# Four down-projection groups by seven block products instead of eight

## The diff under test

Groups 0 and 1 of the first and the third feed-forward layer (`FAST_LAYERS`, `FAST_GROUPS`) do their down projection in four steps, one for two output slices. Both output slices, the even and odd hidden slices and the two halves of the tokens make a 2x2 by 2x2 block product, done with seven products (Strassen's method in Winograd's form) of 4 blocks by half of the tokens. VectorE makes four weight sums per step (`weight_sums`) from the raw halves, and splits two of the seven chunks (`sum_low`); GpSimd splits five. VectorE also makes three sums of hidden slices for each pair of them, and splits them (`even_forms`, `odd_forms`). Two intermediate products are copied from PSUM by ScalarE (`keep`), and VectorE does five additions per step where it did two (`products_taken`). The weight ring is cut into eight chunks of 128x512 in these groups, seven used per step. Column blocks of the stream are laid out anew on the host.

```diff
+FAST_LAYERS = (0, 2)
+FAST_GROUPS = (0, 1)
+FAST_PAIRS = KD // 2
+def down_phases():
+    found = {}
+    for layer, (j, tl, T, g0) in enumerate(((J_F0, TL_F0, T1, G_F0), (J_F1, TL_F1, T2, G_F1), (J_F2, TL_F2, T2, G_F2))):
+        for n, g in enumerate(GROUPS):
+            j, tl = j + 2 * g, tl + 2 * g
+            if layer in FAST_LAYERS and n in FAST_GROUPS:
+                found[layer, n] = Down(len(found), j, tl, T, g0)
+            j, tl, g0 = j + KD, tl + KD, g0 + g
+    return found
+DOWNS = down_phases()
+C_A11, C_S1, C_S2, C_A12, C_S3, C_S4, C_A22 = range(7)
+CHUNK = HW // 2
+SUM_AT = {C_S3: 0, C_S1: 1, C_S2: 2, C_S4: 3}
+RAW_AT = {C_A12: 0, C_A11: 1, C_A22: 2}
+SUM_STEP = {C_S3: 1, C_S1: 1, C_S2: 2, C_S4: 3}
+CHUNK_ORDER = [(0, C_A11), (0, C_S1), (1, C_A11), (0, C_S2), (0, C_A12), (0, C_S3), (0, C_S4)]
+CHUNK_ORDER += [(p, c) for p in range(1, FAST_PAIRS) for c in range(C_A22) if (p, c) not in CHUNK_ORDER]
+def ring(j):
+    return (j + 2 * len([d for d in DOWNS.values() if d.j < j])) % 4
+def chunk_slot(d, p, c):
+    return (2 * ring(d.j) + 7 * p + c) % 8
+def after_down(j):
+    return j - KD in [d.j for d in DOWNS.values()]
...
+        sums_w = carve(2 * 4 * CHUNK).rearrange("p (b c n) -> p b c n", b=2, c=4)
+        hid_even = carve(3 * (T1 // 2))
+        forms = carve(3 * (T1 // 2))
+        carve(-(scratch_at // 4 + at[0]) % 8)
+        form_at = scratch_at + 4 * at[0]
+        carve(2 * 4 * 3 * (T1 // 2))
+        form_hi, form_lo = [nc.alloc_sbuf_tensor_at(f"form_{part}", [P, 4, 3, T1 // 2], F32R,
+                                                    offset=form_at + n * 4 * 12 * (T1 // 2))
+                            for n, part in enumerate(("hi", "lo"))]
+        w_flat = w_raw[:, :, :].rearrange("p a n -> p (a n)")
+        chunks_hi = w_hi[:, :, :].rearrange("p a (b n) -> p (a b) n", b=2)
+        chunks_lo = w_lo[:, :, :].rearrange("p a (b n) -> p (a b) n", b=2)
...
+        def used_at(d, p, c):
+            if c == C_A22:
+                return half_done, d.j + 2 * p + 2
+            return chunk_used, 24 * d.s + CHUNK_ORDER.index((p, c)) + 1
+        def free_at(d, n):
+            return used_at(d, *divmod(n - 8, 7)) if n >= 8 else (half_done, d.j - 3 + n // 2)
...
+        def pair_banks(p):
+            return 2 * (p % 2), 2 * (p % 2) + 1, 4 + p % 2
+        def kept(d, p, n):
+            H = d.T // 2
+            return sq[:, p % 2, n * H:(n + 1) * H]
...
+            def lo_chunk(d, p, c):
+                pool.wait_ge(*hi_at(d, p, c))
+                if c == C_A22:
+                    pool.wait_ge(sum_step, 12 * d.s + 3 * p + 3)
+                src, slot = chunk_source(d, p, c), chunk_slot(d, p, c)
+                for n in range(0, CHUNK, CHUNK // 2):
+                    cols = slice(n, n + CHUNK // 2)
+                    last = nc.gpsimd.tensor_tensor(chunks_lo[:, slot, cols], src[:, cols],
+                                                   chunks_hi[:, slot, cols].bitcast(F32), ALU.subtract)
+                last.then_inc(*((lo_ready, 2) if c == C_A22 else (chunk_lo, 1)))
...
-                lo_part(j)
+            begun = 4
+            for d in DOWNS.values():
+                lo_parts(begun, d.j)
+                for p in range(FAST_PAIRS):
+                    for c in (C_A11, C_A12, C_S3, C_S4, C_A22):
+                        lo_chunk(d, p, c)
+                begun = d.j + KD + 4
+                for j in range(d.j + KD, begun):
+                    lo_part(j, 0, False)
+            lo_parts(begun, HALVES)
             pool.wait_ge(gained, 2)
...
+            def form(d, c, q):
+                H = d.T // 2
+                if c in (C_S2, C_S3, C_A22):
+                    n = (C_S2, C_S3, C_A22).index(c)
+                    return form_hi[:, q, n, 0:H], form_lo[:, q, n, 0:H]
+                k = 2 * q + (1 if c in (C_A12, C_S4) else 0)
+                cols = slice(H, 2 * H) if c in (C_S1, C_S4) else slice(0, H)
+                return g_hi[:, k, cols], g_lo[:, k, cols]
+            def product(d, p, c, q0=0, q1=4):
+                a, b, cc = pair_banks(p)
+                bank = {C_A12: a, C_S1: b, C_S4: b}[c] if c in (C_A12, C_S1, C_S4) else cc
+                if not q0:
+                    pe.wait_ge(*lo_at(d, p, c))
+                    if c == C_A11 and p > 1:
+                        pe.wait_ge(tile_taken, d.tl + 2 * p - 2)
+                    if c == C_S1:
+                        pe.wait_ge(tile_taken, d.tl + (2 * p - 2 if p > 1 else p - 1))
+                    if c == C_S2:
+                        pe.wait_ge(u_copied, 8 * d.s + 2 * p + 1)
+                    if c == C_S3:
+                        pe.wait_ge(u_copied, 8 * d.s + 2 * p + 2)
+                    if c == C_S4:
+                        pe.wait_ge(post_step, 16 * d.s + 4 * p + 1)
+                    if c == C_A22:
+                        pe.wait_ge(post_step, 16 * d.s + 4 * p + 3)
+                opens = c in (C_A11, C_S1, C_A12)
+                out_ap, slot = ps[:, bank, 0:d.T // 2], chunk_slot(d, p, c)
+                for q in range(q0, q1):
+                    if p == 0:
+                        if c in (C_S2, C_S3, C_A22):
+                            pe.wait_ge(form_ready, 4 * d.s + q + 1)
+                        else:
+                            pe.wait_ge(g_ready, d.g0 + 2 * q + (2 if c in (C_A12, C_S4) else 1))
+                    xh, xl = form(d, c, q)
+                    wh, wl = chunks_hi[:, slot, q * P:q * P + P], chunks_lo[:, slot, q * P:q * P + P]
+                    nc.tensor.matmul(out_ap, wh, xh, start=opens and q == 0, stop=False, skip_group_check=True)
+                    nc.tensor.matmul(out_ap, wh, xl, start=False, stop=False, skip_group_check=True)
+                    last = nc.tensor.matmul(out_ap, wl, xh, start=False, stop=q == 3, skip_group_check=True)
+                if q1 == 4:
+                    last.then_inc(*((half_done, 2) if c == C_A22 else (chunk_used, 1)))
+            def down(d):
+                product(d, 0, C_A11), product(d, 0, C_S1), product(d, 1, C_A11)
+                product(d, 0, C_S2, 0, 3), product(d, 0, C_A12, 0, 3)
+                product(d, 0, C_S2, 3), product(d, 0, C_A12, 3)
+                product(d, 0, C_S3), product(d, 0, C_S4), product(d, 0, C_A22)
+                for p in range(1, FAST_PAIRS):
+                    for c in range(1 if p == 1 else 0, 7):
+                        product(d, p, c)
...
+            def weight_sums(d, p):
+                j, b = d.j + 2 * p, p % 2
+                dve.wait_ge(*raw_loaded_at(j))
+                dve.wait_ge(*raw_loaded_at(j + 1))
+                wait(dve, chunk_lo, 16 * d.s + 4 * (p - 1))
+                a11, a12, a21 = raw_chunk(d, p, 1), raw_chunk(d, p, 0), raw_chunk(d, p, 3)
+                at_ = HW * (j % 4) + CHUNK
+                a11_a22 = w_flat[:, at_:at_ + 2 * CHUNK].rearrange("p (a n) -> p a n", a=2)
+                V.tensor_tensor(sums_w[:, b, 0:2, :], a21.unsqueeze(1).to_broadcast([P, 2, CHUNK]), a11_a22,
+                                ALU.subtract).then_inc(sum_step, 1)
+                dve.wait_ge(sum_step, 12 * d.s + 3 * p + 1)
+                V.tensor_tensor(sums_w[:, b, 2, :], a11, sums_w[:, b, 1, :], ALU.subtract).then_inc(sum_step, 1)
+                dve.wait_ge(sum_step, 12 * d.s + 3 * p + 2)
+                V.tensor_tensor(sums_w[:, b, 3, :], a12, sums_w[:, b, 2, :], ALU.subtract).then_inc(sum_step, 1)
+            def sum_low(d, p, c):
+                slot = chunk_slot(d, p, c)
+                dve.wait_ge(*hi_at(d, p, c))
+                V.tensor_tensor(chunks_lo[:, slot, :], chunk_source(d, p, c), chunks_hi[:, slot, :].bitcast(F32),
+                                ALU.subtract).then_inc(chunk_lo_dve, 1)
+            def products_taken(d, p):
+                H, steps = d.T // 2, 16 * d.s + 4 * p
+                a, b, cc = pair_banks(p)
+                upper, lower = h[:, 2 * p, tok(d.T)], h[:, 2 * p + 1, T1 - d.T:T1 - H]
+                last = h[:, 2 * p + 1, T1 - H:T1]
+                if 0 < p < FAST_PAIRS - 1:
+                    weight_sums(d, p + 1)
+                dve.wait_ge(*used_at(d, p, C_S1))
+                V.tensor_tensor(last, ps[:, b, 0:H], last, ALU.add).then_inc(post_step, 1)
+                if p + 1 < FAST_PAIRS:
+                    sum_low(d, p + 1, C_S1), sum_low(d, p + 1, C_S2)
+                dve.wait_ge(u_copied, 8 * d.s + 2 * p + 2)
+                V.tensor_tensor(upper, upper, sq[:, p % 2, 0:2 * H], ALU.add).then_inc(post_step, 1)
+                dve.wait_ge(*used_at(d, p, C_S3))
+                dve.wait_ge(post_step, steps + 1)
+                V.tensor_tensor(last, ps[:, cc, 0:H], last, ALU.add).then_inc(post_step, 1)
+                dve.wait_ge(*used_at(d, p, C_S4))
+                dve.wait_ge(post_step, steps + 2)
+                upper = upper.rearrange("p (c n) -> p c n", c=2)
+                V.tensor_tensor(upper, ps[:, a:a + 2, 0:H], upper, ALU.add).then_inc(post_step, 1)
```

(172 more changed lines are left out.)

56 lines of the change are left out of this document (43 added, 13 removed).

## The program it belongs to

```python
def conv_ffn(h, g_norm, w_in, conv_w, conv_b, w_out):
    xn = rms_norm(h, g_norm)
    a, b = jnp.split(xn @ w_in, 2, axis=-1)          # D_FF = 2816 each
    ap = jnp.pad(a, ((0, 0), (CONV_W - 1, 0), (0, 0)))
    a_conv = conv_b
    for j in range(CONV_W):                           # 3 taps
        a_conv = a_conv + ap[:, j:j + L] * conv_w[j]
    return h + (jax.nn.silu(a_conv) * b) @ w_out

...
    u = rmsnorm(x, norm_ffn_w[l])                     # second block
    up, gate = jnp.split(u @ w_ffn_up[l], 2, axis=-1)
    a = causal_dwconv(up, ffn_conv_w[l], ffn_conv_b[l])
    x = x + (jax.nn.silu(a) * gate) @ w_ffn_down[l]
```

## The kernel as it stood

| | |
|---|---|
| time, median of 3 | 2064.89 us (2064.86 to 2065.51) |
| span of the profiled execution | 2063.2 us |
| TensorE (PE) busy | 2048.2 us, 99% of the span |
| weight loads (PEld) | 1802.8 us, 87% |
| VectorE (DVE) | 1078.0 us, 52% |
| ScalarE (ACT) | 790.7 us, 38% |
| GpSimd (POOL) | 1091.1 us, 53% |
| chain of waits | PE 97%, DVE 2%, ACT 1% |
| mean granted TensorE clock | 0.999 of full speed (2.4 GHz) |

### Profiler output for the unedited kernel

The page is one execution under the profiler, slowest core; times in us unless marked ns, Lnnn a source line. Parts: engine busy times, 40 slices in busy tenths (PEclk is TensorE's granted clock), DMA queues, the critical chain, the costliest instruction groups (busy, mean ns, idle before and its releaser), DMA issues.

```text
span 2063.2 us, 36600 instructions
## 1 busy us (share of the span) xinstructions
PE 2048.2 (99%) x12896; PEld 1802.8 (87%) x12896; DVE 1078.0 (52%) x1869; ACT 790.7 (38%) x1319; POOL 1091.1 (53%) x1347
## 2 busy tenths in 40 slices
PE   9999999999999999999999999999999999999998
PEld 8899899999999988899888898777788888888887
DVE  7777755324236768855544246865512455334154
ACT  5444534322223477624323224444422234223133
POOL 6444356555556622146655557744445556655555
PEclk9999999999999999999999999999999999999999
DMA  5222223323323301122323323322233223323322
GB/s 186 79 75 73 63 82 97 101 82 100 92 83 100 104 32 42 32 88 92 95 90 101 98 86 102 103 82 82 82 92 103 82 89 105 102 82 102 100 84 82
DMA packets 51962, 182.78 MB, mean 89 GB/s; under 512 B 5648, under 2 KB 7824, under 8 KB 51856
## 3 DMA queue, kind: packets, MB, share of 16 engines
q1 hardware_dynamic: 50304, 178.87, 27.9%
q10 hardware_dynamic: 1552, 2.42, 0.4%
HBM read 179.17 MB, written 2.10 MB: 88 GB/s over the span
## 4 chain that ended last, share of the span: by engine, by line
PE 97%; DVE 2%; ACT 1%; issue 0%; DVEq 0%; ACTq 0%
PE ps L645 29%; PE ps L646 29%; PE ps L647 29%; PE ps L961 2%; PE ps L978 1%; PE ps L871 1%; PE ps L971 1%; PE ps L902 1%; PE ps L886 1%; PE ps L716 1%; PE ps L972 0%; PE ps L904 0%; PE ps L1186 0%; PE ps L1172 0%; PE ps L812 0%; PE ps L841 0%
## 5 line engine op out<-in xcount | busy, mean ns | idle before, releaser
L607 POOL TENSOR_TENSOR w_lo<-w_raw,w_hi 128x256 fp32r<-128x256 f32 x1332 | 1081.7, 846 | 949.7 <-ACT w_hi L1897 949.5
L645 PE MATMUL ps<-x_hi,w_hi 128*128 128x264 f32 (+2 forms) x2504 | 823.1, 329 | 0.0
L646 PE MATMUL ps<-x_lo,w_hi 128*128 128x264 f32 (+2 forms) x2504 | 813.6, 325 | 0.0
L647 PE MATMUL ps<-x_hi,w_lo 128*128 128x264 f32 (+2 forms) x2504 | 812.3, 324 | 0.0
L645 PEld LDWEIGHTS ps<-x_hi,w_hi 128*128 128x128 f32 x2504 | 471.3, 188 | 50.0 <-issue 5.4
L646 PEld LDWEIGHTS ps<-x_lo,w_hi 128*128 128x128 f32 x2504 | 470.8, 188 | 42.3 <-issue 0.2
L647 PEld LDWEIGHTS ps<-x_hi,w_lo 128*128 128x128 f32 x2504 | 471.4, 188 | 39.6
L1897 ACT ACTIVATE w_hi<-w_raw 128x1024 fp32r<-128x1024 f32 x333 | 348.8, 1051 | 281.0 <-PE ps L647 275.6
L645 PE MATMUL ps<-g_hi,w_hi 128*128 128x264 f32 (+3 forms) x1160 | 381.2, 329 | 1.0 <-DVE g_lo L1556 1.0
L646 PE MATMUL ps<-g_lo,w_hi 128*128 128x264 f32 (+3 forms) x1160 | 379.8, 327 | 0.0
L647 PE MATMUL ps<-g_hi,w_lo 128*128 128x264 f32 (+3 forms) x1160 | 379.1, 327 | 0.0
(11 more groups left out here) (241 smaller groups left out, 1744.8 us busy)
## 6 DMA issues: line engine op xcount, KB each, us to landing
w_raw<-stream SPq DMA_DIRECT2D x334, 512.0 KB, 3.5
h<-x_t SPq DMA_DIRECT2D x4, 528.0 KB, 7.0
out_t<-h SPq DMA_DIRECT2D x6, 256.0 KB, 2.2
scratch<-rotary_tables ACTq DMA_DIRECT2D x4, 264.0 KB, 6.0
out_t<-h ACTq DMA_DIRECT2D x2, 256.0 KB, 2.3
par<-params ACTq DMA_DIRECT2D x1, 342.0 KB, 5.1
scratch<-positions ACTq DMA_DIRECT2D x1, 256.0 KB, 2.7
cst<-shape_constants ACTq DMA_DIRECT2D x1, 193.0 KB, 6.0
```

What stands on the lines that cost most here:

```text
L607: last = nc.gpsimd.tensor_tensor(w_lo[:, j % 4, cols], w_raw[:, j % 4, cols], w_hi[:, j % 4, cols].bitcast(F32), ALU.subtract)
L645: nc.tensor.matmul(out_ap, w_hi[:, s, c], xh[:, k, cols], start=first, stop=False)
L646: nc.tensor.matmul(out_ap, w_hi[:, s, c], xl[:, k, cols], start=False, stop=False)
L647: return nc.tensor.matmul(out_ap, w_lo[:, s, c], xh[:, k, cols], start=False, stop=last)
```

## Timing with the edit

The kernel now needs 1.1% more time.

| | before | after |
|---|---|---|
| median | 2064.92 us | 2088.33 us (2087.33 to 2089.12, 4 runs) |
| ratio to before | | 1.0113, 95% interval 1.0098 to 1.0127 |
| span of the profiled execution | 2063.2 us | 2087.0 us |
| PE busy, matmuls | 2048.2 us, 12896 | 2039.8 us, 13088 |
| DVE busy | 1078.0 us | 1257.5 us |

The account below looks back on a forecast made before the run. TensorE was taken to bound the kernel wherever the change acts. Saving 21 us of matmuls and adding 3 us of waits per group, 12 in all, gave 2064.9 - 21 + 12 = 2056 us, range 2047 to 2064.

Parts of the forecast that it names:

- The saving: Changed down projections: fewer TensorE matmuls save 5.8 us per 528-token group and 4.7 per 512-token group, 21 us in all.
- the middle of a group: Within a changed group, GpSimd, VectorE and ScalarE fit inside TensorE's step of 10 us, so it should run without waits.
- GpSimd's ten splits of a step: Within a changed group, GpSimd splits five chunks a step at 0.69 us per 256 columns, 6.9 us against TensorE's 10.
- The way to the other side: Contention stretches GpSimd's splits: 1.5 us in 16 steps on top of the 12, ending at 2080 us; slower overall given 0.08.
- The start of a group: First products of each changed group: waits for GpSimd and VectorE add 3 us per group, 12 us in all.
- this wait and its chain: Group start: GpSimd's four splits end 5 to 6 us after the last up tile; third product waits 2 to 3 us.
- VectorE's forms: Group start: three forms and their parts end 8 to 10 us after the last up tile, adding up to 2 us.

Follow-up runs that it names:

- the run that was to bring it forward: Weight sums of steps 0 and 1 made earlier on VectorE, against the changed kernel with its GpSimd order kept; 2096.59 us, 1.0153 of before.

## Review

### Why the prediction was wrong

**The main cause.** The seven products did save what they should, but each of the four changed groups lost 10.9 us in the first two of its four steps, most of it at its third product. The down projections took 182.5 us before and 204.4 after; at the pace of their own later steps they would take 160.9. So 21.6 us were gained and 43.5 lost. The up projections in front of them cost 2.3 more. Of the 43.5, 25.3 us are four waits of 6.3 us of the third product for GpSimd, and 8.4 us are the TensorE clock at half after these waits. The remaining 9.8 are smaller gaps. The profile names 3.6 of them: the last product of the second step waits there for VectorE to add that step's fifth product. To the others it gives no engine. With only the order of GpSimd's and ScalarE's first chunks changed, all work alike, the kernel took 2073.5 us and not 2088.3, 14.8 less. With unused matmuls put into the wait instead, so that the clock stayed full, it took 2080.5 us.

**The saving was right.** I had taken 5.8 us for a group of 528 tokens and 4.7 for one of 512, 21 in all; the later steps give 21.6. That the middle of a group would run without waits held but for the one at the end of the second step: 14 products in 20.43 us are 0.1216 us a matmul. The reason that I gave for it did not hold. I had put GpSimd's ten splits of a step at 6.9 us, and they took 9.8 us, against 9.9 to 10.2 us of a TensorE step, so it was a near thing. The way to the other side that I had named was that VectorE's added work stretches these splits until every step waits, 2080 us. The splits were stretched, but the steps did not wait, so that its number lies near the result is chance.

**The start of a group was mis-sized, and that turned the sign.** The prediction had this wait and its chain (last SiLU, two sums rounded, four chunks split in a row, the third product behind them). It put the wait at 2 to 3 us, with up to 2 more for VectorE's forms (the sums of hidden slices and their splits), and took 3 us per group, 12 in all. It was 43.5: the wait was 6.3 us a group, the half clock 2.1 and the smaller gaps 2.4. Three things were left out or sized wrongly:

- VectorE's lateness reached the SiLU. I took its end from the profile before, 387.57 us, though the change puts the forms of the earlier slices and the weight sums in front of it on VectorE. It ended at 389.90, 2.3 us later.
- A split of GpSimd took 0.98 us per 256 columns there, where I had taken 0.7 to 0.8, and so 7.85 us for four chunks and not 5.6 to 6.4. Over all four groups the median for those with `w_raw` as source is 1.18 us, against 0.74 for the same operation in the kernel before; for those with a weight sum as source it is 0.64. The length goes with what VectorE does beside it. The 8 splits of `w_raw` with no VectorE operation beside them that reads both inputs from SBUF (or one for under 5% of their time) have a median of 0.74 us, and the 48 with such operations for over 95% of their time have 1.19. For the splits of sums these medians are 0.64 (40 splits) and 1.03 (8), and in the kernel before 0.74 (796) and 1.19 (60). The Trainium skill (SBUF — State Buffer, Who interferes with whom) says that such a VectorE instruction contends with a GpSimd one that reads SBUF. The trace agrees in these lengths, and no run here took VectorE's work away to show it.
- The clock. The prediction had none of it. In the first group TensorE ran at 2.4 GHz and stood still from 392.1 to 398.4 us. The granted clock fell to 1.2 GHz at 394.1 and was back at 404.3, so that 27 matmuls were done in the 5.9 us after the wait. With idle time filled by 48 matmuls that nobody reads, the clock stayed full, 45 were done in the same 5.9 us, and the kernel took 2080.5 us. The Trainium skill (TensorE: Matmul & The Clock Gate, HAM oscillation — how this bites in real kernels) tells of a kernel whose waits for DMA let the clock fall, so that the work after each wait starts cold. Here the wait is for another engine, and both traces agree with it: after the four waits of 6.3 us the clock is at half, and with them filled it is not.

**VectorE stood right behind GpSimd.** With the order changed, VectorE's last forms held TensorE for 9.8 us in all. With the new order and the weight sums of steps 0 and 1 made earlier, the down projections came to 174.9 us, under the 182.5 of before, and the kernel took 2069.1 us. The up projections had grown by 11.5 us over before's. Some 3.6 of these came with the earlier sums of step 0: VectorE waited up to 5.0 us for weight halves that were not there yet. With the new order and only the sums of step 1 made earlier, the growth was 7.8 and the total 2065.3. The lengths add up: 7.8 us more in the up projections and 7.6 less in the down ones are 0.2 together, against 0.7 between the medians. So even with GpSimd's wait nearly gone (0.7 us in all) the scheme only breaks even here. In the down projections 14.0 us are left over the pace of the later steps (174.9 against 160.9), of which the profile puts 8.2 down to waits for VectorE.

What stays open: how much of GpSimd's 7.85 us is contention with VectorE; what the 2.3 us of the late SiLU cost by themselves, as the run that was to bring it forward did not; and what the sums and forms would cost if they were spread over earlier slices with the weights loaded in time.

### What to carry to other kernels

A transition between stages is costed with the times of the changed kernel: add the new work to each engine's own queue first, and only then ask when the chain that crosses engines starts. When work is taken off the bounding engine and given to two half idle ones, look not at their mean load but at the first products of a stage, where everything is needed at once. When TensorE waits there for several us, add what the matmuls behind the wait may cost at half clock (8.4 us on top of 25.3 here). The cheapest remedy was order: what is wanted first is rounded and split first.

### What the runs showed that I had not expected

- In the first group the granted clock fell 2.0 us after TensorE had stopped and came back 5.9 us after it had resumed; in the second it was 3.0 and 3.5 us, though the waits were alike. With the order changed, TensorE waited twice in the first group, 0.66 and 2.59 us, and the clock still fell, to a mean of 0.52 in the 6.8 us from 399.0 (the third row of the windows below is the rest of the group). In the third group of the same run, with waits of 1.1 and 2.3 us, it stayed full. In the run with the new order and both sums earlier, one wait of 1.9 us in an up projection was followed by 3.4 us of half clock. With the new order and only the sums of step 1 earlier, where the waits are 1.3 us at most, the start of the first group ran at full clock (the last row):

```profile
389.40:399.00 9.60, 7.05 (x56) 6.62 (x55) 9.26 (x11) 3.00 (x6) 7.85 (x8) 1.00 0.01 3
399.00:405.80 6.80, 6.04 (x26) 5.74 (x27) 4.92 (x8) 3.10 (x6) 3.02 (x4) 0.52 0.47 154
405.80:437.90 32.10, 31.49 (x257) 31.32 (x257) 19.73 (x26) 14.32 (x24) 28.44 (x35) 1.00 0.35 115
```

```profile
390.20:405.00 14.80, 13.07 (x104) 12.46 (x103) 13.20 (x16) 7.21 (x14) 13.28 (x15) 1.00 0.21 73
```

- Idle TensorE time cost more than itself: the 25.3 us of waits in the change cost 33.7 us, since 48 matmuls without use in each wait gave 8.4 us of the down projections back.
- GpSimd kept the pace in the middle of a group by 0.1 to 0.4 us a step, at 56% busy over the whole kernel.
